# Expert layers: high and low token halves side by side as one 512-column operand

### What is the reference?

```python
def peer_ffn(h, wq, keys, u, v):          # h: 256 tokens x 1024, u and v: 16384 x 1024
    q = (h @ wq).reshape(B, S, PEER_HEADS, 2, half)
    s1 = jnp.einsum('bshd,hnd->bshn', q[..., 0, :], keys[:, 0])
    s2 = jnp.einsum('bshd,hnd->bshn', q[..., 1, :], keys[:, 1])
    v1, i1 = lax.top_k(s1, PEER_TOPK)
    v2, i2 = lax.top_k(s2, PEER_TOPK)
    ...
    sc, j = lax.top_k(cand, PEER_TOPK)
    experts = e1 * PEER_NKEYS + e2
    gates = jax.nn.softmax(sc, axis=-1)
    ...
    def block(args):
        ht, et, gt = args
        act = jax.nn.gelu(jnp.einsum('td,ted->te', ht, u[et]), approximate=False)
        return jnp.einsum('te,ted->td', gt * act, v[et])
```

### What does the change do?

For blocks 1 to 125 of both expert layers, `hlo` and `hhi` now lie side by side in one buffer `H`, and `mm_pairs` multiplies `sh` with both at once: eight matmuls of 512 columns, then eight of `sl` with `hhi` into columns 0 to 255. ScalarE copies columns 256 to 511 to an SBUF buffer (`uhalf`), VectorE adds columns 0 to 255 to it (`usum`), and ScalarE applies GELU to the sum one block later. The bank is free after `usum`. To make room for `H`, the arena shrinks and the weight buffers move. `mm_pairs` itself is unchanged:

```diff
--- before.py
+++ after.py
@@ -104,8 +104,8 @@
 
 TOLD_ON = {}
 for _sem, _events in (
-        ("gla_ac", "bf softplus lexp decay kdrow meanS ysq varL rstd o osq oln orr silu_r"),
-        ("gla_ve", "cumsum ldiff dd level qd kd centred normed yb"),
+        ("gla_ac", "uhalf bf softplus lexp decay kdrow meanS ysq varL rstd o osq oln orr silu_r"),
+        ("gla_ve", "usum cumsum ldiff dd level qd kd centred normed yb"),
         ("gla_pe", "gate lmm kdT kv mean var gla oss"),
         ("cmp_ac", "cmpS kc_sq kc_ln kc_r Lexp PcT"),
         ("cmp_ve", "blk hid hrep kc kc_v kcn lcS Lc Pc"),
@@ -298,9 +298,9 @@
     chunks = lambda a, c: a.rearrange("p (c t) -> p c t", c=c)
 
 
-    AR, XR, A = 22016, 6144, 3 * WSLOT
+    AR, XR, A = 22016, 4096, 3 * WSLOT
     hT_at = (nc.sbuf_base + 31) // 32 * 32
-    hTf = sb("hT", 2048)
+    hTf = sb("hT", 4096)[:, 0:2048]
     mem_at = (nc.sbuf_base + 31) // 32 * 32
     mem = sb("mem", NW * WSLOT + AR + XR)
     wring = [mem[:, A + AR + XR:]] + [mem[:, i * WSLOT:(i + 1) * WSLOT] for i in range(3)]
@@ -313,12 +313,12 @@
     def in_f32r(name, lo, n):
         return nc.alloc_sbuf_tensor_at(f"r_{name}", [128, n], F32R, offset=mem_at + 4 * (A + lo))
 
-    hhi = in_f32r("hhi", AR, 2048)
-    hlo = nc.alloc_sbuf_tensor_at("r_hlo", [128, 2048], F32R, offset=hT_at)
-    hhi_raw_r = hhi[:, :].bitcast(F32)
-    hhi_raw_f = arena[:, AR:AR + 2048]
+    H = nc.alloc_sbuf_tensor_at("r_h", [128, 4096], F32R, offset=hT_at)
+    hlo, hhi = H[:, 0:2048], H[:, 2048:4096]
+    h_pairs = H[:, :].rearrange("p (w x) -> p w x", w=2)
+    hhi_raw_r = hhi.bitcast(F32)
     GH, GL = in_f32r("gh", 0, 2048), in_f32r("gl", 2048, 2048)
-    SH, SL = ([in_f32r(f"s{w}{i}", AR + 2048 * (i + 1) + 1024 * (w == "l"), 1024) for i in range(2)] for w in "hl")
+    SH, SL = ([in_f32r(f"s{w}{i}", AR + 2048 * i + 1024 * (w == "l"), 1024) for i in range(2)] for w in "hl")
     hhiv, hlov = chunks(hhi[:, :], 8), chunks(hlo[:, :], 8)
     ghiv, glov = chunks(GH[:, :], 8), chunks(GL[:, :], 8)
     xT, hT = chunks(xTf[:, :], 8), chunks(hTf[:, :], 8)
@@ -1274,6 +1274,8 @@
     AHEAD = [4 * sum(AFTER[g] < j for g in range(64)) for j in range(128)]
 
 
+    PAIRED = range(1, 126)
+    u_half = [small[:, 0:256], small[:, 256:512]]
     mixed = arena[:, 8192:10240].rearrange("p (n d) -> p n d", n=4)
     x_squares = chunks(arena[:, 10240:12288], 8)
 
@@ -1380,6 +1382,9 @@
             score_copies(ac, 3)
             for j in range(128):
                 hi(ac, (U + V)[j + 1])
+                if j - 1 in PAIRED:
+                    ac.wait_ge("usum", layer, j - 1)
+                    gelu(ac, j - 1, u_half[(j - 1) % 2])
                 if j == C_FROM - 8:
                     ac.wait_ge("gmax", layer)
                     ac.activation(GT, GT, ACT.Exp).then_inc("gexp", layer)
@@ -1411,14 +1416,10 @@
                     ac.wait_ge("scored", layer, 3, 1)
                 elif j >= J_LATE:
                     ac.wait_ge("eT", layer, 1)
-                n = AHEAD[j]
-                if n:
-                    if j >= C_FROM + 3:
-                        ac.wait_ge("gated", layer, "tile", j - 2)
-                    d = ac.activation(gtmp[:, j % 2, 0:n], PS[:, j % 4, 0:n], ACT.Gelu)
-                if n < 256:
-                    d = ac.activation(av[:, j, n:256], PS[:, j % 4, n:256], ACT.Gelu)
-                d.then_inc("gelu", layer, j)
+                if j in PAIRED:
+                    ac.activation(u_half[j % 2], PS[:, j % 4, 256:512], COPY).then_inc("uhalf", layer, j)
+                else:
+                    gelu(ac, j, PS[:, j % 4, :])
             ac.ready(LNEXP)
             for j in range(128):
                 if j < 127:
@@ -1436,6 +1437,16 @@
                     square(ac, 2, c, x_squares)
                 else:
                     square(ac, 4, c)
+
+        def gelu(ac, j, src):
+            n = AHEAD[j]
+            if n:
+                if j >= C_FROM + 3:
+                    ac.wait_ge("gated", layer, "tile", j - 2)
+                d = ac.activation(gtmp[:, j % 2, 0:n], src[:, 0:n], ACT.Gelu)
+            if n < 256:
+                d = ac.activation(av[:, j, n:256], src[:, n:256], ACT.Gelu)
+            d.then_inc("gelu", layer, j)
 
         def hots_ac(ac, g):
             s = 4 * (g % 2)
@@ -1596,6 +1607,9 @@
                         hots(g + 2)
                 if j:
                     gate_tile(j - 1)
+                if j in PAIRED:
+                    ve.wait_ge("uhalf", layer, j)
+                    ve.tensor_tensor(u_half[j % 2], PS[:, j % 4, 0:256], u_half[j % 2], ADD).then_inc("usum", layer, j)
             coef_low(ve, 0)
             gate_tile(127)
             for j in range(128):
@@ -1709,7 +1723,12 @@
                         last = pe.transpose(PS[:, b, 128 * i:128 * i + 128], m[:, w], ident)
                     last.then_inc("eTp", layer, t)
                     emptied[b] = ("eT", layer, t)
-                block_T(pe, U[j], j % 4, ("gelu", layer, j), after_norm=None if j else k)
+                if j in PAIRED:
+                    bank_wait(pe, j % 4)
+                    mm_pairs(pe, U[j], j % 4, h_pairs, hhiv)
+                    emptied[j % 4] = ("usum", layer, j)
+                else:
+                    block_T(pe, U[j], j % 4, ("gelu", layer, j), after_norm=None if j else k)
                 for g in GROUPS[j]:
                     b = 4 + g % 4
                     bank_wait(pe, b)
```

### What does the profiler show before the change?

How to read it: one execution, slowest core, us unless ns; L and a number is a source line. 1 busy time by engine, 2 the same in 40 slices (tenths; PEclk the granted TensorE clock), 3 DMA queues, 4 the chain that set the end, 5 groups by cost and what they waited for, 6 DMA issues and landing times.

```text
span 2367.5 us, 41396 instructions
## 1 busy us (share of the span) xinstructions
PE 2342.1 (99%) x16391; PEld 2155.2 (91%) x16391; DVE 1720.7 (73%) x3243; ACT 1334.9 (56%) x2530; POOL 466.9 (20%) x411
## 2 busy tenths in 40 slices
PE   8999999999999999999999999999999999999999
PEld 8899999999987888888999999998888888899998
DVE  7967999777777777667599977785555555747864
ACT  6664445666545554566544467665455455666643
POOL 4720000688300000011000038870000000003000
PEclk9999999999999999999999999999999999999999
DMA  7233555444587878742255554446666665334452
GB/s 284 82 129 128 181 187 178 145 133 134 176 275 258 273 262 268 282 148 104 96 189 183 182 171 129 132 128 205 195 194 192 193 241 193 147 111 175 178 192 76
DMA packets 93287, 421.85 MB, mean 178 GB/s; under 512 B 10324, under 2 KB 12956, under 8 KB 85160
## 3 DMA queue, kind: packets, MB, share of 16 engines
q1 hardware_dynamic: 92784, 418.84, 52.4%
q10 hardware_dynamic: 312, 0.37, 0.1%
HBM read 415.98 MB, written 3.18 MB: 177 GB/s over the span
## 4 chain that ended last, share of the span: by engine, by line
PE 91%; DVE 6%; ACT 2%; DMA 1%; issue 1%; ACTq 0%; DVEq 0%
PE PS L170 90%; DVE r_sl L191 1%; DVE mem L191 1%; DVE mem L199 1%; ACT mem L181 1%; ACT r_sh L181 1%; DMA mem<-in_v 1%; PE PS L173 0%; DVE mem L205 0%; DVE mem L211 0%; DMA cst<-in_cst 0%; DVE hT L199 0%; DVE r_gl L199 0%; ACT L188 0%; DVE mem L195 0%
## 5 line engine op out<-in xcount | busy, mean ns | idle before, releaser
L191 DVE TENSOR_TENSOR r_sl<-mem,r_sh 128x1024 fp32r<-128x1024 f32 (+2 forms) x750 | 896.2, 1196 | 499.9 <-ACT r_sh L181 497.8
L181 ACT ACTIVATE r_sh<-mem 128x1024 fp32r<-128x1024 f32 (+2 forms) x750 | 768.5, 1025 | 495.1 <-PE PS L170 412.6
L170 PE MATMUL PS<-r_hhi,r_sh 128*128 128x256 f32 (+1 forms) x2832 | 713.5, 289 | 5.5 <-ACT r_hhi L181 2.8
L170 PE MATMUL PS<-r_hlo,r_sh 128*128 128x256 f32 (+1 forms) x2704 | 666.0, 284 | 1.3 <-DVE r_hlo L199 1.2
L170 PEld LDWEIGHTS PS<-r_hhi,r_sh 128*128 128x128 f32 (+1 forms) x2832 | 541.7, 191 | 13.1 <-issue 7.7
L170 PEld LDWEIGHTS PS<-r_hlo,r_sh 128*128 128x128 f32 (+1 forms) x2704 | 517.0, 191 | 6.1 <-DVE r_hlo L199 3.8
L196 POOL TENSOR_SCALAR xT<-cst,mem 128x128 f32<-128x128 f32 x256 | 332.0, 1308 | 546.2 <-ACT mem L181 492.9
L170 PE MATMUL PS<-r_hhi,r_sl 128*128 128x256 f32 (+1 forms) x2832 | 401.7, 284 | 1.0 <-DVE r_sl L191 0.8
L170 PEld LDWEIGHTS PS<-r_hhi,r_sl 128*128 128x128 f32 (+1 forms) x2832 | 366.8, 192 | 2.5 <-DVE r_sl L191 2.0
L181 ACT ACTIVATE mem<-PS 128x256 f32<-128x256 f32 (+26 forms) x560 | 184.9, 340 | 323.8 <-PE PS L170 322.2
L170 PE MATMUL PS<-r_sh,r_ch 128*128 128x512 f32 x1024 | 276.1, 390 | 2.0 <-ACT r_sh L181 2.0
(11 more groups left out here) (171 smaller groups left out, 2582.7 us busy)
## 6 DMA issues: line engine op xcount, KB each, us to landing
mem<-in_u SPq DMA_DIRECT2D x256, 512.0 KB, 3.5
mem<-in_v SPq DMA_DIRECT2D x256, 512.0 KB, 4.4
mem<-in_w SPq DMA_DIRECT2D x16, 2048.0 KB, 8.0
mem<-in_ada SPq DMA_DIRECT2D x48, 512.0 KB, 4.9
mem<-in_in SPq DMA_DIRECT2D x9, 2048.0 KB, 8.1
mem<-in_wq SPq DMA_DIRECT2D x8, 2048.0 KB, 8.1
mem<-in_od_in SPq DMA_DIRECT2D x6, 2048.0 KB, 10.2
mem<-in_ev_in SPq DMA_DIRECT2D x5, 2048.0 KB, 13.8
```

What stands on the lines that cost most here:

```text
L170: return self.did(self.e and self.e.matmul(out, lhsT, rhs, start=start, stop=stop, skip_group_check=skip))
L181: return self.did(self.e and self.e.activation(out, in_, func, **kw))
L191: return self.did(self.e and self.e.tensor_tensor(out, a, b, op))
```

### What were the times without the change?

| | before |
|---|---|
| median of 3 runs | 2370.48 us (2370.0 to 2371.52) |
| profiled execution, own time | 2369.33 us |
| its span | 2367.5 us |
| TensorE (PE) busy | 2342.1 us, 99% |
| VectorE (DVE) busy | 1720.7 us, 73% |
| ScalarE (ACT) busy | 1334.9 us, 56% |
| TensorE in the chain that ended last | 91% |
| mean granted TensorE clock | 0.998 |

### What did the forecast say?

The prediction took VectorE probably to set the pace in the first three fifths of each expert layer, with TensorE's saving kept in the last 50 blocks. Its sum was 2370.5 + 22 - 12, about 2380 us, range 2357 to 2399.

### Faster or slower?

Slower: a run takes 0.62% more time than it did.

The changed kernel took 2385.37 us median (2383.91 to 2387.57, 4 runs), beside 2370.24 us for the kernel before in the same comparison: ratio 1.0062, 95% interval 1.005 to 1.0074. It is slower by 15 us, and the forecast was 2380 us.

A forecast was written before the change was run, and what follows sets the result against it.

The forecast's parts named there:

- VectorE's time in blocks 1 to 75 of each expert layer: First three fifths of each layer: the added sum makes VectorE's block 3.00 to 3.08 us, above the 2.88 of before.
- The size of that term: Cost of the added sum early in each layer: about 0.15 us over 72 blocks and two layers, 22 us.
- the gain in the late blocks: Last 50 blocks of each layer: paired matmuls save TensorE 0.12 us a block, 12 us over both layers.
- VectorE and ScalarE have room in the late blocks: Last 50 blocks, VectorE busy 115.66 and ScalarE 101.50 of 150 us: sum and copy, about 0.4 us each, should fit.
- The hand-over: Every paired block: VectorE waits for TensorE's end and ScalarE's copy; copy, sum, GELU could add some more, no size given.
- The way it could have ended faster: Sum costs VectorE 0.2 us net, fits its free 0.22 us; most of 30 us returns, about 2350 us; chance faster 0.16.

### Why the forecast held, and where its terms were off

The change lets TensorE multiply the high weights with both halves of the tokens at once, and makes VectorE add the two halves of each result. The kernel went from 2370.2 to 2385.4 us. Below, the early stage is blocks 0 to 75 of each expert layer, the late stage blocks 76 to 127.

**The main cause, as forecast: VectorE's time in blocks 1 to 75 of each expert layer.** There VectorE cuts the weights and also picks the experts, and was busy for 2.66 us of a block's 2.88. The added sum of 256 columns takes 0.41 us, and 0.33 us from its start to the next start; together that is 2.99 us, and in the middle of the stage (210 to 390 us) a block took 2.98. The cutting of the weights stands behind the sum in VectorE's order, and TensorE's weight loads waited 20.3 us for it between 200 and 400 us. With the sum cut to 16 columns in blocks 1 to 75 and every wait left in place the kernel took 2353.6 us, 32 us less than the changed kernel; with an unused addition of 256 columns put into blocks 1 to 75 of the kernel before, nothing else touched, it took 2387.3 us, 16 us more than before. The Trainium skill, page "VectorE: DVE Perf Modes", section on the TRN2 errata, gives (N + 151) / 0.96 ns for an fp32 sum of N columns. The estimate from it is 424 ns at 256 columns, and the trace agrees within 4% (410 to 414 ns); at 16 columns it is 174 ns, beside 159 measured.

**The size of that term.** Forecast were 0.15 us over 72 blocks and two layers, 22 us; measured were 9.5 us in each early stage, 19 us. Right in mechanism, a little too large: over the 75 blocks 9.5 us is 0.13 us each. The middle of the stage shows 0.10 (2.98 less 2.88); the rest lies at its ends, 1.14 us of it in one wait of each layer:

```profile
417.84 2.06 PE L170 MATMUL PS<-r_h,r_sh 128*128 128x512 f32 x8 [1.14 <-ACT r_sh L181]
```

**The step that was mis-sized: the gain in the late blocks.** The forecast priced a 512-column matmul at 0.225 us, from the products with `v` (445 in 100 us), took 0.12 us off TensorE's block, and gave the 50 late blocks of both layers 12 us. Measured were 2.7 to 2.8 us in each late stage, 5.5 us. Three things shrink it. First, the wrong row was used. Eight paired matmuls take 1.85 us, 0.231 each, and an undisturbed block 2.79 us where the old form took 2.88: 0.09 us. The kernel before already had this very form in its MLP, and its trace showed the price (TensorE's timeline, kernel before):

```profile
2302.32 2.00 PE L170 MATMUL PS<-r_hid,r_sh 128*128 128x512 f32 x8
2304.16 1.12 PE L170 MATMUL PS<-r_hid,r_sl 128*128 128x256 f32 x8
2305.11 0.28 PE L170 MATMUL PS<-r_hhi,r_sh 128*128 128x256 f32 x1
```

From 2302.32 to 2305.11 is 2.79 us. Second, a block that follows one-hot matmuls begins slower, and a little more so with pairs. The changed kernel's timeline there:

```profile
501.24 2.09 PE L170 MATMUL PS<-r_h,r_sh 128*128 128x512 f32 x8
503.18 1.11 PE L170 MATMUL PS<-r_h,r_sl 128*128 128x256 f32 x8
504.13 1.05 PE L170 MATMUL PS<-xT 128*128 128x128 f32 x8
```

That block takes 2.89 us. In the kernel before, such a block ran from 600.25 to 603.20, 2.95 us. The mean over the 48 such blocks of the first layer is 2.955 us before and 2.883 in the changed kernel, so 0.072 us is left, 3.6 us over 50 blocks. Why the first matmul after the one-hots is slower in both kernels was not tried. Third, TensorE waits once in each layer ahead of the first one-hot matmuls. TensorE and VectorE of the changed kernel there:

```profile
439.62 2.02 PE L170 MATMUL PS<-xT 128*128 128x128 f32 x16 [0.71 <-DVE xT L191]
```

```profile
438.19 0.42 DVE L191 TENSOR_TENSOR small<-PS,small 128x256 f32<-128x256 f32 x1 [2.57 <-ACT small L181]
438.53 0.36 DVE L196 TENSOR_SCALAR xT<-cst,mem 128x128 f32<-128x128 f32 x1
```

VectorE builds the one-hot operands (`xT`) behind the sum in its order, and that sum waits for TensorE's block and ScalarE's copy. The kernel before has no such wait, and the kernel with pairs in the late blocks alone has it as well, 0.71 us too. 3.6 less 0.7 is 2.9 us, beside the 2.7 to 2.8 measured.

**VectorE and ScalarE have room in the late blocks, as forecast.** Between 450 and 600 us VectorE rose from 115.66 to 131.13 us of 150 and ScalarE from 101.50 to 116.56, TensorE stayed busy for all 150, and with pairs in blocks 76 to 125 alone the kernel took 2366.8 us, 4.4 less than before (ratio 0.9982, 0.9973 to 0.9992).

**The hand-over.** The forecast allowed for an extra cost of copy, sum and GELU waiting for each other. It is small. In the late stage it is the 0.71 us a layer told above. In the early stage there is next to none: it took 226.7 us in the changed kernel and 225.9 in the kernel before with the unused addition. The 0.8 us between them may come from the place where TensorE waited 1.14 us for ScalarE, just behind a table load of ScalarE at 415 us; that was not isolated.

**The way it could have ended faster** was a sum that costs VectorE only 0.2 us net and fits into its free 0.22 us, with about 2350 us. The sum cost 0.33 us, so this did not happen; the run with 16 columns made it happen and landed at 2353.6 us, the early stage at 211.7 us against 217.2 before.

The sum by measured terms: 2370.2 + 2 x 9.5 - 2 x 2.75 = 2383.7 us, beside 2385.4 measured. The rest is mostly the 1.7 us before the first expert layer, which the runs do not explain. That the forecast of 2380 us came so near owes something to luck: it had the loss 3 us too large and the gain 6.5 us too large, and these partly cancel.

### What carries over to other kernels?

Before giving an engine one more operation per block, subtract its busy time in that very stage from the block's time: 0.22 us of room against 0.33 us of net cost decided this case, while the average over the whole kernel (73% busy) looked harmless. A change that helps one stage and hurts another can be kept where it helps: pairs in the late blocks alone took 2366.8 us, in all blocks 2385.4, beside 2371.2 and 2370.2 for the kernel before. And price an operation from a row of the same form, if the kernel has one anywhere, rather than from a row of the same size.

### What did the runs show of the hardware?

- Doubling the columns from 256 to 512 saves little here: two matmuls of 256 columns take 0.24 us, one long 0.225 us in the products with `v` and 0.231 us in the paired form, whose operand lies in two pieces 2048 elements apart. Whether the two pieces cost the 0.006 us was not tried. The Trainium skill, page "TensorE: Matmul & The Clock Gate", section "Back-to-back issue gap", names about 131 ns for a sustained 512-column matmul with its weight load; the traces here show 225 to 231 ns at a granted clock of 1.00, and the measurement decides.
- Busy shares of TensorE did not rank the kernels. Matmul busy time was 2342.1 us before and 2342.0 us after, though TensorE now waits and the time is 15 us longer. Weight loads were busy for 91% before, 86% in the changed kernel and 87% in the run with the short sum, which is the fastest of them, because the paired form loads the high weights half as often. The Trainium skill, page "Perfetto Trace Analysis", section "Identifying the Most-Contended Engine", calls the first of these measures no good sign of how near a kernel is to its limit, and the trace agrees; it names the share of weight loads in its place. Here that share did not rank the kernels either: 87% stands beside the shortest time and 91% beside a longer one.
